# Tile starts on multiples of 256 bytes, and two convolution projections made for 516 instead of 528 positions

### What is the reference?

```python
h = jnp.concatenate([meta, x], axis=1)            # 16 + 512 positions
a = rmsnorm(h, norm_mix_g[i])
proj = a @ w_in[i]
q, k, v, qi, ki, wi, cu, cb, cc, ga, gb = jnp.split(proj, PROJ_SPLITS, axis=-1)
y_attn = dsa_attention(...) @ w_attn_out[i]        # top-256 of an index score
y_conv = (cb * short_conv(cc * cu, conv_w[i])) @ w_conv_out[i]   # causal, 3 taps
mixed = jax.nn.sigmoid(ga) * y_attn + jax.nn.sigmoid(gb) * y_conv
h = h + mixed @ w_out[i]
f = rmsnorm(h, norm_ffn_g[i])
h = h + (jax.nn.silu(f @ w_gate[i]) * (f @ w_up[i])) @ w_down[i]
out = rmsnorm(h, norm_final_g)
return out[:, N_META:]                             # the meta positions are dropped
```

### What was edited?

The region allocator begins at a multiple of 256 bytes instead of 64, and the region of AH and AL is moved up to the next multiple of 256. The projections `cu` and `cc` read AH and AL from position 12 (`CONV_AT`) and fill two PSUM halves of 258 columns each, instead of all 528 positions in halves of 264. ScalarE and VectorE take 516 columns out into U. The flag `wide` becomes the width of a half. By the allocator's arithmetic (its base of 16481 bytes on this core), the weight tiles began 128 bytes past a multiple of 256 before and begin on one after; AH, AL, BH and BL began 64 bytes past one before and begin on one after.

```diff
@@
+CONV_AT = META - 4
+CONV_HALF = (N - CONV_AT) // 2
@@
-        top = [(nc.sbuf_base + 63) // 64 * 64]
+        top = [(nc.sbuf_base + 255) // 256 * 256]
@@
         LAMV = solo("LAMV", [P, 4, 32])
 
+        top[0] = (top[0] + 255) // 256 * 256
         r_a = region(2 * 4 * KC * N)
@@
+        def conv_cols(c):
+
+            return U[:, bass.ds(c, 1), CONV_AT:N].rearrange("p o (a n) -> p (o a) n", a=2)
@@
-            def panel(name, i, at, rhs, ready, wide=False, rows=P, kc=KC, ks=None, owner=None, fresh=False):
+            def panel(name, i, at, rhs, ready, wide=0, rows=P, kc=KC, ks=None, owner=None, fresh=False):
@@
-                                last = mm(PJ[0:rows, s, h, 0:HALF], w[:, w_at, k, 0:rows], a[:, k, h * HALF:(h + 1) * HALF], start=st, stop=sp_)
+                                last = mm(PJ[0:rows, s, h, 0:wide], w[:, w_at, k, 0:rows], a[:, k, h * wide:(h + 1) * wide], start=st, stop=sp_)
@@
+            a_conv = (AH[:, :, CONV_AT:N], AL[:, :, CONV_AT:N])
@@
-            stage("cu", a_wide, mix, wide=True)
-            stage("cc", a_wide, mix, wide=True)
+            stage("cu", a_conv, mix, wide=CONV_HALF)
+            stage("cc", a_conv, mix, wide=CONV_HALF)
@@
-            copies("cu", lambda c: pick(U, c), wide=True)
+            with act.Fori(0, COUNT["cu"] // 2) as i:
+                for j in range(2):
+                    after("cu", i * 2 + j)
+                    go(conv_cols(i * 2 + j), PJ[:, slot_of("cu", j), :, 0:CONV_HALF], ACT.Copy).then_inc(freed["act"], 1)
@@
-                    u = cols(pick(U, i * 2 + j), N)
-                    tt(u, u, PJ[:, slot_of("cc", j), :, 0:HALF], ALU.mult).then_inc(freed["dve"], 1)
+                    u = conv_cols(i * 2 + j)
+                    tt(u, u, PJ[:, slot_of("cc", j), :, 0:CONV_HALF], ALU.mult).then_inc(freed["dve"], 1)
```

More of the change, by code:

```diff
@@ L649, in _ @@
             mix = (a_lo, A_USE["mix"])
-            panel("ki", 0, 0, a_wide, mix, wide=True, rows=IDX_DIM + IDX_HEADS)
+            panel("ki", 0, 0, a_wide, mix, wide=HALF, rows=IDX_DIM + IDX_HEADS)
             stage("qi", a_x, mix)
@@ L679, in _ @@
                     index_product(n)
-            stage("k", a_wide, mix, wide=True)
+            stage("k", a_wide, mix, wide=HALF)
             pe.wait_ge(relu_done, QB * IDX_HEADS)
             def v_panel(par, c):
-                panel("v", par, c, a_wide, mix, wide=True)
+                panel("v", par, c, a_wide, mix, wide=HALF)
             def v_turn(par, c):
```

### What does the profiler show before the change?

The page is one execution under the profiler, slowest core; times in us unless marked ns, Lnnn a source line. Parts: engine busy times, 40 slices in busy tenths (PEclk is TensorE's granted clock), DMA queues, the critical chain, the costliest instruction groups (busy, mean ns, idle before and its releaser), DMA issues.

```text
span 1670.0 us, 23354 instructions
## 1 busy us (share of the span) xinstructions
PE 1618.6 (97%) x7899; PEld 1314.4 (79%) x7899; DVE 828.1 (50%) x1149; ACT 392.3 (23%) x770; POOL 928.7 (56%) x545
## 2 busy tenths in 40 slices
PE   4999999999999999999999999999988999999998
PEld 3769999987787888788888887776666788888886
DVE  6157850234434255642342346764576772674475
ACT  4121120033333012110010014444544330120122
POOL 4445555544445667666666656663226666666653
PEclk9999999999999999999999999999989999999999
DMA  5323323322222423333333323321012323233322
GB/s 157 92 63 89 89 77 89 89 63 54 73 63 69 145 82 101 101 88 101 89 100 89 100 77 103 87 76 44 29 42 63 101 88 101 88 100 89 99 77 89
DMA packets 266901, 142.59 MB, mean 85 GB/s; under 512 B 6254, under 2 KB 263558, under 8 KB 266710
## 3 DMA queue, kind: packets, MB, share of 16 engines
q1 hardware_dynamic: 264629, 139.23, 28.8%
q10 hardware_dynamic: 2208, 2.49, 0.4%
HBM read 137.38 MB, written 4.19 MB: 85 GB/s over the span
## 4 chain that ended last, share of the span: by engine, by line
PE 92%; DVE 5%; ACT 1%; issue 1%; DMA 0%; DVEq 0%; ACTq 0%; SPq 0%
PE PS L575 71%; PE PS L573 11%; PE PS L820 1%; PE PS L731 1%; PE PS L712 1%; DVE CT L1491 1%; PE PS L665 1%; PE PS L937 1%; ACT L L1186 1%; PE PS L811 1%; PE PS L830 1%; PE PS L722 1%; PE PS L637 1%; DVE L L1672 0%; DVE L L1652 0%
## 5 line engine op out<-in xcount | busy, mean ns | idle before, releaser
L511 POOL TENSOR_SCALAR WH<-RAW 128x1024 fp32r<-128x1024 f32 (+1 forms) x259 | 288.4, 1113 | 696.6 <-DMA RAW<-in_w_in_dram 296.3
L513 POOL TENSOR_TENSOR WL<-RAW,WH 128x1024 fp32r<-128x1024 f32 (+1 forms) x259 | 625.1, 2414 | 21.6
L575 PE MATMUL PS<-BH,WH 128*128 128x512 f32 x928 | 370.2, 399 | 2.6 <-issue 2.6
L575 PE MATMUL PS<-BH,WL 128*128 128x512 f32 x928 | 366.6, 395 | 0.0
L575 PE MATMUL PS<-BL,WH 128*128 128x512 f32 x928 | 366.5, 395 | 0.0
L575 PE MATMUL PS<-AH,WH 128*128 128x512 f32 x816 | 333.7, 409 | 3.6 <-DVE AL L1521 2.1
L575 PE MATMUL PS<-AH,WL 128*128 128x512 f32 x816 | 324.6, 398 | 0.0
L575 PE MATMUL PS<-AL,WH 128*128 128x512 f32 x816 | 323.1, 396 | 0.1
L575 PEld LDWEIGHTS PS<-BH,WH 128*128 128x128 f32 x928 | 174.1, 188 | 48.4 <-issue 5.4
L575 PEld LDWEIGHTS PS<-BH,WL 128*128 128x128 f32 x928 | 174.0, 187 | 43.8 <-issue 1.7
L575 PEld LDWEIGHTS PS<-BL,WH 128*128 128x128 f32 x928 | 174.1, 188 | 42.9
(11 more groups left out here) (290 smaller groups left out, 1611.4 us busy)
## 6 DMA issues: line engine op xcount, KB each, us to landing
RAW<-in_w_in_dram SPq DMA_DIRECT2D x89, 512.0 KB, 3.7
RAW<-in_w_ff_up_dram SPq DMA_DIRECT2D x44, 512.0 KB, 3.8
RAW<-in_w_gate_dram SPq DMA_DIRECT2D x22, 512.0 KB, 3.8
RAW<-in_w_up_dram SPq DMA_DIRECT2D x22, 512.0 KB, 3.8
RAW<-in_w_down_dram SPq DMA_DIRECT2D x16, 512.0 KB, 4.2
RAW<-in_w_ff_down_dram SPq DMA_DIRECT2D x16, 512.0 KB, 4.2
RAW<-in_w_out_dram SPq DMA_DIRECT2D x10, 512.0 KB, 4.2
RAW<-in_w_conv_out_dram SPq DMA_DIRECT2D x8, 512.0 KB, 4.2
```

The source lines that it names most:

```text
L511: nc.gpsimd.tensor_scalar(WH[:, slot, 0:kc], RAW[:, slot, 0:kc], 1.0, 1.0, ALU.mult, ALU.mult).then_inc(w_hi, 1)
L513: nc.gpsimd.tensor_tensor(WL[:, slot, 0:kc], RAW[:, slot, 0:kc], WH[:, slot, 0:kc].bitcast(F32), ALU.subtract).then_inc(w_ready, 1)
L575: last = mm(bank_of(name, i)[0:rows], w[:, w_at, k, 0:rows], a[:, k, :], start=st, stop=sp_)
```

### How long did it take before?

| | before |
|---|---|
| median of 3 runs | 1677.93 us (1669.76 to 1681.72) |
| the profiled execution's own time | 1671.7 us |
| its span in the profile | 1670.0 us |
| PE busy | 1618.6 us (97%), 7899 matmuls |
| PEld (weight loads) busy | 1314.4 us (79%) |
| POOL busy | 928.7 us (56%) |
| DVE busy | 828.1 us (50%) |
| ACT busy | 392.3 us (23%) |
| granted TensorE clock | 0.992 of full speed |

### Faster or slower?

The kernel now needs 1.1% less time.

| | before | after |
|---|---|---|
| median | 1673.06 us (6 runs, 1669.76 to 1681.72) | 1654.40 us (6 runs, 1649.53 to 1662.20) |
| ratio, 95% interval | | 0.9885 [0.9851, 0.9919] |
| the profiled execution's own time | 1671.7 us | 1649.5 us |
| its span | 1670.0 us | 1647.8 us |
| PE busy | 1618.6 us | 1595.5 us |

The kernel became 1.15% faster, 18.7 us by the medians. Three more runs had brought the median before from 1677.93 to 1673.06 us. The forecast of 1667 us was 12.6 us too high and its range began 2.6 us above the result; "faster by over 1%", which came, had been given a chance of 0.25.

A forecast was written before the change was run, and what follows sets the result against it. TensorE was taken to bound the kernel almost everywhere. From 1677.9 us, 1.9 us for narrower halves and 9.7 us for the starts of BH and BL gave 1666.3 us, stated as 1667 us, range 1657 to 1677.

The forecast's parts named there:

- the narrower halves: Projections cu and cc: 258 instead of 264 columns save 2.5 ns on each of 768 matmuls, 1.9 us in all.
- What bounds the kernel: Whole kernel: TensorE bounds it almost everywhere, with 92% of the chain, so only the spacing of matmuls counts.
- The tile starts: Matmuls on BH and BL: rows moved onto multiples of 256 save 3.5 ns on each of 3 x 928, 9.7 us.
- The weights: Weight tiles of the matmuls: already on a multiple of 128 bytes, so moving them was expected to give nothing.
- AH and AL only swap their rows: Matmuls on AH and AL: the change only swaps which rows are well placed, so nothing is gained there.
- The base: Whole kernel: the time before the change from which the savings were subtracted, 1677.9 us.

### Why the kernel became faster than predicted

**The main cause.** The matmuls of 512 columns on BH and BL went from 233.3 to 226.7 ns from start to start, because the change put these tiles and the weight tiles at the same place modulo 256 bytes. BH and BL are the high and low parts of the activations for 512 positions. There are 2784 of these matmuls (3 x 928), in the trace before nearly all on the chain that sets the end: 6.6 ns each make 18.4 us, the narrower halves add 1.4 us, and the medians are 18.7 us apart (1673.06 to 1654.40 us, ratio 0.9885 [0.9851, 0.9919]). What shows that it is the distance of the two and not either start: with both tiles 64 bytes past a multiple of 256 and nothing else changed the kernel took 1654.5 us, ratio 0.9892 [0.9866, 0.9919], with these matmuls at 226.7 ns. In the same stage of 384 matmuls they stayed at 233.3 ns with only the weights moved onto a multiple of 256, at 232.4 ns with only the operands moved, and at 233.3 ns with the two 32 bytes apart; these three kernels ran once each.

**What bounds the kernel: right.** The forecast said that TensorE carries the time and that only the distance between matmuls counts. PE is 92% of the chain of waits before and after. The 516 columns made ScalarE's copy of a convolution panel 602 ns instead of 612 and VectorE's product 692 ns instead of 704, and the two projections still took what TensorE needed for them. It is not so everywhere in every execution: in the traces of three other kernels (both tiles at 64, the new starts alone, the convolution alone) TensorE had 84 to 87% of the chain, and in one stage of the second block's feed-forward it waited 1.8 us for ScalarE and VectorE.

**The narrower halves: right in kind, a little smaller.** 1.9 us were forecast, 2.5 ns on each of 768 matmuls. The two stages took 92.52 us after and 93.92 us before, 1.4 us less, 1.8 ns a matmul; with this part of the change alone they took 92.53 us and the kernel 1670.9 us, ratio 0.9993 [0.9978, 1.0007], nothing that the total can show.

**The tile starts: the failed step.** The forecast compared 96 matmuls on AH, 22.23 us, with 96 on BH, 22.40 us, took the 1.8 ns between them as the mean of rows at no cost and rows at some cost, and supposed that a row of AH is well placed when it starts on a multiple of 128, every second one. That made 3.5 ns a row and 9.7 us. The well placed rows are those with the same place modulo 256 as the weights, one in four. The same 1.8 ns spread over one row in four is 7 ns a row, and 6.6 were measured; 2784 times 6.6 ns is 18.4 us, 8.7 us more than forecast. The rule itself fails, not only its size: with both tiles 64 bytes past a multiple of 256 no row of BH is on a multiple of 128, and the whole gain was there; with BH on multiples of 256 and the weights left where they were, at most 0.9 of the 6.6 ns was. The data for it was in the trace before: averaged over a stage, the quickest chunk of AH (230 to 231 ns) came once in four chunks, and not twice. Reading starts rounded to 10 ns over seven chunks, I saw sums of 0.69 and 0.70 us alternate and took that for a pattern of two.

**The weights: wrong.** The forecast held that they were placed well enough at 128 bytes past a multiple of 256 and that nothing hung on them. With the weights moved and nothing else that the matmuls on BH read, from 128 to 64 bytes past a multiple of 256, the time fell from 1671.8 to 1654.5 us. With the operands on multiples of 256 and the weights left at 128, where the forecast's rule gives the full gain, the kernel took 1666.6 us in its one run.

**AH and AL only swap their rows: right in the number, by another rule.** AH and AL are the activations in rows of 2112 bytes. 96 matmuls on AH took 22.23 us before and after. But the rows that swap are not those on multiples of 128: it is one in four, the one at the weights' place, before and after. With operands 32 bytes past the weights, where no row of AH is at their place, the same 96 took 22.40 us.

**The base: 4.9 us of the miss.** The forecast counted from 1677.93 us, a median of three runs; six gave 1673.06 us. With 11.6 us off that base it would have read 1661.5 us; the tile starts were 8.7 us short and the narrower halves 0.5 us too large. With the range moved down by the same 4.9 us, to 1652.1, the result would have lain inside it, by luck: the mechanism was wrong all the same.

**What stays open.** Why the distance matters. The Trainium skill, page "TensorE: Matmul & The Clock Gate", section "Step-by-step: what each phase is for", says that TensorE reads SBUF through two independent ports, one for the streaming operand and one for the weights; no run here measured a port. That the pace hangs on the distance of the two addresses suggests that the two streams still touch each other somewhere, but this is argued, not shown, and nothing here says why the equal place is the quick one. And some things fit no simple table. With the weights at 0 and the operands at 64, one stage of the first block's feed-forward and the projections at the head of the second block ran at about 229 ns and the other stages at 233.3 ns, on the same tiles at the same distance; with the operands at 0 and the weights at 128 one stage ran at 233.3 ns and the others at 232.4. On AH, with no row at the weights' place, the first 96 matmuls ran at 233.3 ns but the long stages at 232.2 to 232.5, hardly above the 231.6 to 232.0 that they show with one row in four at it. So an unequal start costs up to 6.6 ns here, not always all of it; only an equal start was at 226.7 to 226.8 ns in every long stage on BH, in each of the three kernels that have it. Distances under 32 bytes and between these were not run on BH.

The same page, section "Step-by-step: what each phase is for", gives about 216 ns for 512 columns back to back at the full clock. The best pace measured here for 512 columns, 226.7 ns, is above it, with a weight load of 188 ns beside every matmul.

### What carries over to other kernels?

Where matmuls with fresh weights run back to back and set the time, look at where the moving operand and the weights start, modulo 256 bytes, and make the two equal for every chunk; which place it is did not matter here (0 and 64 were alike). Where the weights of a chunk are a multiple of 256 bytes too (512 here), a row length that is one keeps the match for all chunks, and one of 2112 bytes loses it for three in four. When rows of one kind differ in place, average the start-to-start distance for each place over a whole stage before choosing the period: a mean of all of them fits several patterns, and each gives another price. And where two addresses can matter, move one at a time before pricing either.

### What did the runs show of the hardware?

- The start-to-start distance of a 512-column fp32r matmul with its own weight load was 226.7 ns with operand and weights at an equal place modulo 256 bytes, 232.4 ns at 128 bytes apart (233.3 in one stage), and 233.3 ns at 32 and 192; at 64 apart it was 233.3 ns in most stages and about 229 ns in one long and several short ones. The granted clock was 1.00 in these stages (the 2.4 GHz level).
- A weight load beside BH or BL took 187 to 189 ns on the mean in all of these kernels, so the difference does not show in its own duration; the median of PE's rows for these matmuls went from 394 to 389 ns.
- The Trainium skill, page "SBUF — State Buffer", section "Operand start alignment", asks only for a multiple of the element size and says that its rule "is about legality, not speed". All starts here meet it, and the kernel's time moved by 1.1% among them.
